# First gated projections in four pieces by contraction, three at once, each behind one conditioning block

## The chip, the cores and the metric

The kernel runs on one core of a Trainium2 chip. The metric is the device time in microseconds. The kernel before took 1514.24 us (median of 3 runs, 1512.15 to 1514.93). All arithmetic is in float32.

## The reference, cut to what matters

Two transformer blocks run one after the other on 256 positions of 1024 features. The change acts at the start of the first. There `s_lat` and `s_ctx` are the silu of two conditioning vectors; their product with `w_ada` gives shift and scale for the 256 positions and for the 256 context positions.

```python
mod_lat = s_lat @ p['w_ada'] + p['b_ada']
mod_ctx = s_ctx @ p['w_ada'] + p['b_ada']
sh_m, sc_m, gt_m, sh_f, sc_f, gt_f = jnp.split(mod_lat[:, None, :], 6, axis=-1)
csh_m, csc_m, ... = jnp.split(mod_ctx, 6, axis=-1)
u_ctx = h_ctx * (1 + csc_m) + csh_m
kv = u_ctx @ w_in[:, K_OFF:G_OFF] + b_in[K_OFF:G_OFF]        # the context's keys and values
u_lat = h_lat * (1 + sc_m) + sh_m
q, k, v, g, glu, gates = split(u_lat @ w_in + b_in)
za, zb = jnp.split(glu, 2, axis=-1)
z = za * jax.nn.sigmoid(zb)
z = depthwise_conv(z, conv_dw, conv_dw_b)                     # 31 taps
...
```

Behind it come retention with rotary positions, the merge of the branches, a layer norm, and a mixture of 32 experts; the second block has window attention, a gated mixer and 16 experts.

## The kernel before

Activations are held with features on the partitions: 8 tiles of 128 x 256. Every projection is a job of TensorE of 32 matmuls, each 128 x 128 by 128 x 256, and reads one weight block of 2048 KB that SyncE loads into one of eight bays; some bays share their memory with activations (bay 3 is `RA`, whose first half is also the context `ctxT`). A job writes one of two accumulator pairs `PP[0]` and `PP[1]`, in turn, and waits until the job before the last has been taken out of its pair (`pair_free`). At the start TensorE makes four conditioning blocks (`ada` 0, 2, 1, 3: a product, a copy by VectorE, a turn into columns, a sum), of which 0 and 1 are the shift and 2 and 3 the scale of all features. Then come the gated projections `glu` 0 to 3 (the first in the order of the contraction), and the keys, queries and values. ScalarE scales the context (`modulate(1, ...)`) and then takes the sigmoid of each `glu` job; VectorE multiplies it out, which frees the pair, and does 16 steps of the convolution after each.

Of the kernel before, what the change touches and what calls it, by code (L numbers as in the profile page):

```python
# [75 lines left out]
ROUNDS = {"mix1": (0, 1, 2), "moe0": (4, 2, 3, 6, 5, 0, 1, 7), "mix2": (0, 1, 2, 4), "moe1": (7, 0, 3, 6, 1, 2, 4, 5)}  # L76


ADA_FIRST = (0, 2, 1, 3)
EARLY_BAYS = (0, 1, 2, 4, 5)  # L80
# [5 lines left out]
def make_jobs():  # L86

    jobs, loads, dense = [], [], 0
    at = dict.fromkeys(ROUNDS, 0)

    def bay_of(phase):
        at[phase] += 1
        if phase == "mix1":
            n = at[phase] - 1
            return EARLY_BAYS[n] if n < len(EARLY_BAYS) else ROUNDS[phase][(n - len(EARLY_BAYS)) % len(ROUNDS[phase])]
        return ROUNDS[phase][(at[phase] - 1) % len(ROUNDS[phase])]

    def experts(n):
        for e in range(EXPERTS[n] - 2):
            for q in range(3):  # L100
                jobs.append(dict(src=f"moe{n}", b=3 * e + q, kind="moe", half=0, w=len(loads), i=len(jobs)))
                loads.append(dict(src=f"moe{n}", b=3 * e + q, bay=bay_of(f"moe{n}")))

    order = (("mix1", (("ada", 4, ["ada"]), ("glu", 4, ["cm8"]), ("k", 2, ["cm8", "cm8c"]),
# [5 lines left out]
    for n, (phase, parts) in enumerate(order):  # L110
        for src, count, kinds in parts:
            first = sum(x["src"] == src for x in loads)
            for b in ADA_FIRST if src == "ada" and not first else range(first, first + count):
                for half, kind in enumerate(kinds):
                    jobs.append(dict(src=src, b=b, kind=kind, half=half, w=len(loads), i=len(jobs), pair=dense % 2, use=dense // 2))
                    dense += src != "ada" or b < 4 or b == 11
                loads.append(dict(src=src, b=b, bay=bay_of(phase)))
        experts(n)
    last_of = {j["w"]: j["i"] for j in jobs}
    for w, x in enumerate(loads):  # L120
        before = [v for v in range(w) if loads[v]["bay"] == x["bay"]]
        x["nth"], x["prev"] = len(before), before[-1] if before else None
    return jobs, {(j["src"], j["b"], j["half"]): j for j in jobs}, loads, last_of


def build(nc, a):
# [3 lines left out]
    with ExitStack() as ctx:  # L130
# [155 lines left out]
        ld_c, ld_vec, ld_rest, ld_x, ld_ctx, ld_wr, ld_glu = (sem(n) for n in ("ld_c", "ld_vec", "ld_rest", "ld_x", "ld_ctx", "ld_wr", "ld_glu"))  # L286
# [60 lines left out]

        def job_wait(eng, j):

            eng.wait_ge(job_done, j["i"] + 1)  # L350
# [22 lines left out]
        def _(sp):  # L373
# [34 lines left out]
            for w in range(4):  # L408
                load(w)
            sp.dma_start(hT[:, :, :], a["xT"]).then_inc(ld_x, 16)  # L410
            for half, done in enumerate((ld_glu, w_full[loads[4]["bay"]])):
                h = slice(half * BLK // 2, (half + 1) * BLK // 2)
                sp.dma_start(bays[loads[4]["bay"]][:, h], a["w_glu"][0, :, h]).then_inc(done, 16)
            sp.dma_start(vec[:, :], a["vec"]).then_inc(ld_vec, 16)
            sp.wait_ge(w_full[loads[2]["bay"]], 16)
            sp.dma_start(row[:, :], a["rows"].partition_broadcast(P)).then_inc(ld_rest, 16)
            sp.dma_start(const[:, :], a["const"]).then_inc(ld_rest, 16)
            load(5)
            sp.dma_start(ctxT, a["ctxT"]).then_inc(ld_ctx, 16)
            for w in range(6, at[0]):  # L420
                if w == 8:
                    sp.dma_start(wr[0][:, :, :], a["wr0"]).then_inc(ld_wr, 16)
                    sp.dma_start(wr[1][:, :, :], a["wr1"]).then_inc(ld_wr, 16)
                load(w)
# [76 lines left out]
        def _(act):  # L501
# [11 lines left out]
            act.wait_ge(u_mod, 1)  # L513
            act.wait_ge(ld_x, 16)
            modulate(0, range(2), hT, uT)
            act.wait_ge(u_mod, 2)
            modulate(0, range(4, 6), hT, uT)
# [5 lines left out]
            for b in range(4):  # L523
                j = J["glu", b, 0]
                job_wait(act, j)
                act.wait_ge(ld_vec, 16)
                for i in range(2):
                    ins = nc.scalar.activation(raw[:, 2 * (b % 2) + i, :], PP[j["pair"]][:, 2 + i, :], ACT.Sigmoid,
                                               bias=col("b_zb", 2 * b + i))
                ins.then_inc(sig_ready, 1)  # L530

            def raw_copy(r, src, b, bias):
# [3 lines left out]
                if r:  # L536
                    act.wait_ge(rope_done, r)
                else:
                    act.wait_ge(pair_free[1], J["glu", 3, 0]["use"] + 1)
# [231 lines left out]
        def _(pe):  # L771
            def job(j, tiles=None, between=None):
# [5 lines left out]
                if kind == "ada":  # L778

                    for k in range(DT):  # L780
                        at, late = 32 * (k % 4), j["b"] - 4
                        x = sT[:, k, 0:32] if late < 0 else sT[:, k, 8 - late:40 - late]
                        ins = pe.matmul(out[at:at + 32, 0:2, :].rearrange("p a n -> p (a n)"), x, W[:, k * 512:(k + 1) * 512],  # L783
                                        start=k < 4 and late <= 0, stop=k >= 4 and late in (-4, -3, -2, -1, 7), tile_position=(0, at))
# [33 lines left out]
            def idle_matmuls(n):  # L818

                for _ in range(n):  # L820
                    pe.matmul(flat(MB[0])[:, 0:P], idle[:, 0:P], idle[:, P:2 * P], start=True, stop=True)
# [14 lines left out]
            def turn_ada(b, nth):  # L836

                pe.wait_ge(ada_kept, nth + 1)
                for c in range(4):
                    ins = pe.matmul(PP[J["ada", b, 0]["pair"]][:, 2, 2 * c:2 * c + 2], adaR[:, nth % 2, c * P:(c + 1) * P],  # L840
                                    pick, start=True, stop=True)
                ins.then_inc(ada_turned, 1)

# [10 lines left out]
            for n, b in enumerate(ADA_FIRST):  # L854
                job(J["ada", b, 0])
                turn_ada(b, n)
                if n < 3:
                    idle_matmuls(5)
            idle_matmuls(6)

            def first_half():
                pe.wait_ge(ld_glu, 16)
                pe.wait_ge(u_ready, 1)
                pe.wait_ge(u_second, 1)

            def second_half():
                w_wait(pe, J["glu", 0, 0]["w"])
                pe.wait_ge(u_ready, 2)
                pe.wait_ge(u_second, 2)
            deep_job(J["glu", 0, 0], uT, {0: first_half, 4: second_half})  # L870
            for b in range(1, 4):
                job(J["glu", b, 0])
            pe.wait_ge(ld_rest, 32)

            for b in range(2):
                job(J["k", b, 0])
                pe.wait_ge(u_ready, 3)
# [374 lines left out]
        def _(dve):  # L1252
# [8 lines left out]
            def modulation(b, nth):  # L1261

                dve.wait_ge(ada_turned, nth + 1)
                j = J["ada", b, 0]
                T = PP[j["pair"]][:, 2, 0:8].rearrange("p (c r) -> p c r", r=2)
                for r in range(2):
                    ins = V_.tensor_tensor(modT[:, r, 4 * b:4 * b + 4], T[:, :, 1 - r], b_ada[:, 4 * b:4 * b + 4], ALU.add)
                evac(j, ins)
                if b in (2, 3):
                    part = modT[:, :, 4 * b:4 * b + 4]  # L1270
                    say(dve, V_.tensor_scalar(part, part, 1.0, None, ALU.add), u_mod, b - 1)
# [20 lines left out]
            def keep_ada(b, nth):  # L1292
                job_wait(dve, J["ada", b, 0])
                if nth >= 2:
                    dve.wait_ge(ada_turned, nth - 1)
                say(dve, V_.tensor_copy(adaR[:, nth % 2, :], PPt[J["ada", b, 0]["pair"]][:, 0, :]), ada_kept, nth + 1)
            for n, b in enumerate(ADA_FIRST):
                keep_ada(b, n)
                modulation(b, n)
            dve.wait_ge(ld_x, 16)  # L1300
            for first in (2, 6):
                for t in (first, first + 1):
                    ins = V_.tensor_scalar(uT[:, t, :], hT[:, t, :], modT[:, 0, 8 + t:9 + t], modT[:, 0, t:t + 1], ALU.mult, ALU.add)
                ins.then_inc(u_second, 1)
# [38 lines left out]
            for b in range(4):  # L1343
                j = J["glu", b, 0]
                dve.wait_ge(sig_ready, b + 1)
                for i in range(2):
                    ins = V_.scalar_tensor_tensor(zpad[:, 2 * b + i, HALO:HALO + L], PP[j["pair"]][:, i, :],
                                                  col("b_za", 2 * b + i), raw[:, 2 * (b % 2) + i, :], ALU.add, ALU.mult)
                evac(j, ins)
# [582 lines left out]
def layout(i):  # L1932
# [6 lines left out]
    d["w_ada"] = blocks(i["w_ada"][0])  # L1939
    d["w_q"], d["w_k"], d["w_v"], d["w_g"], d["w_gates"] = (blocks(w_in[:, s]) for s in (q, k, v, g, gates))  # L1940
    d["w_glu"] = blocks(np.stack([w_in[:, za].reshape(D, 4, 256), w_in[:, zb].reshape(D, 4, 256)], axis=2).reshape(D, 2 * D))
    d["w_ret"] = blocks(i["w_ret_out"][0], 256)
# [56 lines left out]
```

## Time and profile before

| | value |
|---|---|
| median of the runs | 1514.24 us |
| the profiled execution: its own time, its span | 1514.14 us, 1512.3 us |
| busy: PE, PEld, DVE, ACT | 1463.0, 941.3, 490.9, 226.7 us |
| PE busy in 0 to 30, 30 to 60, 60 to 90, 90 to 120 us | 23.20, 30.00, 30.00, 30.00 us |
| granted TensorE clock in each of these | 1.00 |
| DMA, mean busy share in the same four stretches | 0.93, 0.89, 0.45, 0.26 |
| full rate of the DMA queues where they are the limit | 427 GB/s |
| ten idle matmuls at 12.83 us | 1.36 us in all |
| one convolution step on DVE | 485 ns |
| DVE idle before the sum of the first context projection (113.22 us) | 17.62 us |

The span runs from the first to the last instruction; the measured time of the execution is a little longer. PE is TensorE's matmuls, PEld its weight loads, DVE is VectorE, ACT is ScalarE, SPq the queue from which SyncE issues transfers. A float32 matmul shows as two instructions. The granted clock is a share of full speed.

### The profile page before, as it was taken

The page shows a single profiled execution, that of the slowest core. Times are in us where ns is not written, and L with a number is a line of the kernel's source. Part 1 is how long each engine was busy: PE and PEld are TensorE (multiplying, and loading weights), DVE is VectorE, ACT ScalarE, POOL GpSimd, SP SyncE. Part 2 cuts the span into 40 slices and gives each one's busy share as a digit, 9 for nine tenths or more (in the row PEclk, how much of TensorE's full clock was granted, in tenths as well). Part 3 has the DMA queues.
Part 4 walks back from the last instruction along what each step waited for, and adds up shares of the span by engine and source line. Part 5 has one row for each costly group of instructions (what it writes and reads, how often), then busy time and mean ns, then how long its engine had stood idle before and what let it go on. Part 6 is the DMA issues. An engine that isn't in the chain of part 4 may idle for free.

```text
span 1512.3 us, 19230 instructions
## 1 busy us (share of the span) xinstructions
PE 1463.0 (97%) x8282; PEld 941.3 (62%) x8282; DVE 490.9 (32%) x1060; ACT 226.7 (15%) x438; POOL 17.8 (1%) x38
## 2 busy tenths in 40 slices
PE   8999999999999999999999998999999999999996
PEld 6888644564688887555555444445788886455542
DVE  1637866643102135223222121214223252211122
ACT  1210300231213004201111010112121022111011
POOL 0000000000000010000000000000010000000000
PEclk9999999999999999999999999999999999999999
DMA  9623322583434486999999999997564747999985
GB/s 388 271 86 112 112 83 105 184 317 132 156 127 163 169 354 241 371 427 428 427 426 427 428 427 428 428 421 322 144 224 158 281 167 289 429 426 428 427 336 249
DMA packets 36184, 435.42 MB, mean 288 GB/s; under 512 B 4336, under 2 KB 5752, under 8 KB 9736
## 3 DMA queue, kind: packets, MB, share of 16 engines
q1 hardware_dynamic: 33264, 427.89, 69.6%
q0 software_dynamic: 1664, 4.52, 0.8%
q10 hardware_dynamic: 1176, 1.84, 0.8%
q8 instruction: 63, 1.03, 0.3%
q14 instruction: 17, 0.14, 0.0%
HBM read 431.61 MB, written 2.62 MB: 287 GB/s over the span
## 4 chain that ended last, share of the span: by engine, by line
PE 83%; DMA 15%; DVE 1%; issue 1%; ACT 0%; SPq 0%; POOL 0%; DVEq 0%; POOLq 0%
PE PP L794 26%; PE PP L1069 17%; PE PP L805 12%; PE PP L1084 9%; PE MB L1053 5%; DMA ZC<-in_w_moe 5%; PE PP L832 4%; DMA RA<-in_w_moe 2%; DMA ring<-in_w_moe 2%; DMA Vc<-in_w_moe 2%; DMA uT<-in_w_moe 2%; PE PP L1045 1%; DMA Vc<-in_w_ada 1%; PE MB L910 1%; PE PP L783 1%; PE MB L896 1%
## 5 line engine op out<-in xcount | busy, mean ns | idle before, releaser
L794 PE MATMUL PP<-uT,ring 128*128 128x256 f32 x960 | 208.8, 379 | 0.0
L794 PEld LDWEIGHTS PP<-uT,ring 128*128 128x128 f32 x960 | 182.0, 190 | 25.1 <-issue 0.5
L805 PE MATMUL PP<-ring,uT 128*128 128x512 f32 x288 | 125.1, 593 | 0.0
L1335 DVE SCALAR_TENSOR_TENSOR ZC<-ZC,vec 128x256 f32<-128x256 f32 x240 | 116.4, 485 | 8.6
L1069 PE MATMUL PP<-ring,const 128*64 128x256 f32 x992 | 112.1, 380 | 5.1 <-DMA ring<-in_w_moe 4.8
L1053 PE MATMUL MB<-V 64*128 64x512 f32 x400 | 112.4, 640 | 1.7 <-DVE V L1718 0.9
L1697 DVE TENSOR_SCALAR V<-V 128x1 f32<-128x1 f32 x50 | 7.7, 154 | 309.2 <-PE PP L1069 309.2
L1069 PEld LDWEIGHTS PP<-ring,const 128*64 128x64 f32 x992 | 72.2, 137 | 49.0 <-issue 11.6
L805 PEld LDWEIGHTS PP<-ring,uT 128*128 128x128 f32 x288 | 54.4, 190 | 67.6 <-issue 67.6
L1712 DVE SCALAR_TENSOR_TENSOR V<-V 128x256 f32<-128x256 f32 x100 | 48.5, 485 | 108.7 <-PE MB L1053 94.0
L1084 PE MATMUL PP<-ring,const 128*64 128x512 f32 x336 | 76.7, 598 | 0.1
L658 ACT ACTIVATE V<-PP 128x256 f32<-128x256 f32 x50 | 19.2, 383 | 379.3 <-PE PP L1069 379.3
L1069 PE MATMUL PP<-ZC,const 128*64 128x256 f32 x512 | 58.3, 380 | 6.5 <-DMA ZC<-in_w_moe 6.3
L1069 PE MATMUL PP<-RA,const 128*64 128x256 f32 x512 | 58.3, 380 | 4.1 <-DMA RA<-in_w_moe 3.9
L662 ACT ACTIVATE const<-small 128x512 f32 x50 | 31.8, 636 | 168.2 <-PE PP L1069 167.8
L805 PE MATMUL PP<-ring,RA 128*128 128x512 f32 x128 | 55.6, 592 | 0.0
L794 PE MATMUL PP<-Vc,ring 128*128 128x256 f32 x256 | 55.6, 379 | 0.0
L1069 PEld LDWEIGHTS PP<-ZC,const 128*64 128x64 f32 x512 | 36.6, 137 | 29.1 <-DMA ZC<-in_w_moe 9.0
L1069 PEld LDWEIGHTS PP<-RA,const 128*64 128x64 f32 x512 | 36.6, 137 | 28.5 <-DMA RA<-in_w_moe 8.4
L794 PEld LDWEIGHTS PP<-Vc,ring 128*128 128x128 f32 x256 | 48.6, 190 | 6.6
L1084 PEld LDWEIGHTS PP<-ring,const 128*64 128x64 f32 x336 | 22.3, 136 | 47.0 <-issue 45.1
L1053 PEld LDWEIGHTS MB<-V 64*128 64x128 f32 x400 | 30.3, 184 | 30.4 <-issue 30.1
(399 smaller groups left out, 1641.9 us busy)
## 6 DMA issues: line engine op xcount, KB each, us to landing
ring<-in_w_moe SPq DMA_DIRECT2D x54, 2048.0 KB, 18.7
RA<-in_w_moe SPq DMA_DIRECT2D x22, 2048.0 KB, 16.0
ZC<-in_w_moe SPq DMA_DIRECT2D x22, 2048.0 KB, 17.4
KQ<-in_w_moe SPq DMA_DIRECT2D x18, 2048.0 KB, 18.7
Vc<-in_w_moe SPq DMA_DIRECT2D x17, 2048.0 KB, 18.4
extra<-in_w_moe SPq DMA_DIRECT2D x17, 1792.0 KB, 16.5
ring<-in_w_ada SPq DMA_DIRECT2D x11, 2048.0 KB, 8.4
ring<-in_w_gates SPq DMA_DIRECT2D x7, 2048.0 KB, 7.8
```

The lines of the kernel that those rows point to most:

```text
L658: nc.scalar.activation(sg, bank[0][:, 0:L], ACT.Silu).then_inc(m["sg_ready"], 1)
L662: nc.scalar.activation(xs, xsc[:, :, bass.ds(at, SLOTS)], ACT.Copy).then_inc(m["xs_ready"], 1)
L783: ins = pe.matmul(out[at:at + 32, 0:2, :].rearrange("p a n -> p (a n)"), x, W[:, k * 512:(k + 1) * 512], start=k < 4 and late <= 0, stop=k ...
L794: ins = pe.matmul(out[:, c, :], W[:, k * width + at:k * width + at + P], X[:, k, :], start=k == 0, stop=k == K - 1)
L805: ins = pe.matmul(out[:, 2 * t:2 * t + 2, :].rearrange("p a n -> p (a n)"), X[:, k, t * P:(t + 1) * P], W[:, k * 512:(k + 1) * 512], start ...
L832: ins = pe.matmul(out[:, c, :], W[:, k * 512 + c * P:k * 512 + (c + 1) * P], X[:, k, :], start=k == 0 and c % 2 == 0, stop=k == DT - 1 and ...
L896: ins = pe.matmul(out[:, m, :], keys[:, h, m * P:(m + 1) * P], qT[:, h, :], start=True, stop=True)
L1053: ins = pe.matmul(acc[t][g], S[rows, t * P:(t + 1) * P], ys[rows, :], start=first, stop=done == "acc_done", tile_position=(SLOTS * g, 0))
L1069: ins = pe.matmul(bank[q][SLOTS * g:SLOTS * (g + 1), 0:L], x[:, k, :], weights(W, k * 512 + g * 256, 256), start=k == 0, stop=k == DT - 1, ...
L1084: ins = pe.matmul(bank[2][SLOTS * g:SLOTS * (g + 1), :], hts[:, c % 2, SLOTS * (c // 2):SLOTS * (c // 2 + 1)], weights(W, c * D + g * 512, ...
L1335: ins = V_.scalar_tensor_tensor(conv[:, t, :], zpad[:, t, k:k + L], tap, conv[:, t, :], ALU.mult, ALU.add)
L1712: linked(V_.scalar_tensor_tensor(Sk[:, c], placer[:, c], slotcol, weightr[:, c], ALU.is_equal, ALU.mult), k, c + 2)
```

## The change

The weights of `glu` 0, 1 and 2 are laid out anew as four pieces, one for each quarter of the contraction (two feature tiles), each with the columns of all three jobs. The columns of the first 2048 conditioning weights are reordered, so that conditioning block b holds shift and scale of feature tiles 2b and 2b + 1. TensorE makes one conditioning block, and then piece after piece adds its quarter to all three jobs; the product and the turn of the next block stand between them. `glu` 0 and 1 accumulate in the two pairs, `glu` 2 in `MB[2]` and `MB[3]`, and `glu` 3 takes the pair of `glu` 0. The first four conditioning blocks use `MB[0]` and `MB[1]` instead of the pairs. The transfers are issued in another order, with the context behind the third gated job, since the fourth piece lies in bay 3. The bays of the first expert stage are renamed to fit the new count.

```diff
-ROUNDS = {"mix1": (0, 1, 2), "moe0": (4, 2, 3, 6, 5, 0, 1, 7), "mix2": (0, 1, 2, 4), "moe1": (7, 0, 3, 6, 1, 2, 4, 5)}
-ADA_FIRST = (0, 2, 1, 3)
-EARLY_BAYS = (0, 1, 2, 4, 5)
+ROUNDS = {"mix1": (0, 1, 2), "moe0": (4, 0, 3, 6, 5, 1, 2, 7), "mix2": (0, 1, 2, 4), "moe1": (7, 0, 3, 6, 1, 2, 4, 5)}
+PIECES = 4
+EARLY_BAYS = (0, 1, 0, 1, 2, 4, 5, 3)
...
-    order = (("mix1", (("ada", 4, ["ada"]), ("glu", 4, ["cm8"]), ("k", 2, ["cm8", "cm8c"]),
+    order = (("mix1", (("ada", 4, ["ada"]), ("piece", PIECES, []), ("glu", 4, ["cm8"]), ("k", 2, ["cm8", "cm8c"]),
...
             first = sum(x["src"] == src for x in loads)
-            for b in ADA_FIRST if src == "ada" and not first else range(first, first + count):
+            for b in range(first, first + count):
                 for half, kind in enumerate(kinds):
                     jobs.append(dict(src=src, b=b, kind=kind, half=half, w=len(loads), i=len(jobs), pair=dense % 2, use=dense // 2))
-                    dense += src != "ada" or b < 4 or b == 11
-                loads.append(dict(src=src, b=b, bay=bay_of(phase)))
+                    dense += (src != "ada" or b == 11) and (src, b) != ("glu", 2)
+                    if src == "glu" and b < 3:
+                        jobs[-1]["w"] -= 1
+                if src != "glu" or b == 3:
+                    loads.append(dict(src=src, b=b, bay=bay_of(phase)))
+    pieces = [w for w, x in enumerate(loads) if x["src"] == "piece"]
+    last_of |= {w: last_of[pieces[-1]] for w in pieces}
...
+        piece = [w for w, x in enumerate(loads) if x["src"] == "piece"]
+
+        def glu_at(b, c):
+
+            return MB[2 + c // 2][:, c % 2, :] if b == 2 else PP[J["glu", b, 0]["pair"]][:, c, :]
...
             sp.dma_start(lead[:, :], a["lead"]).then_inc(ld_c, 16)
-            for w in range(4):
-                load(w)
-            sp.dma_start(hT[:, :, :], a["xT"]).then_inc(ld_x, 16)
-            for half, done in enumerate((ld_glu, w_full[loads[4]["bay"]])):
-                h = slice(half * BLK // 2, (half + 1) * BLK // 2)
-                sp.dma_start(bays[loads[4]["bay"]][:, h], a["w_glu"][0, :, h]).then_inc(done, 16)
+            load(0)
+            sp.dma_start(hT[:, 0:2, :], a["xT"][:, 0:2, :]).then_inc(ld_x, 16)
+            load(piece[0])
+            load(1)
+            sp.dma_start(hT[:, 2:8, :], a["xT"][:, 2:8, :]).then_inc(ld_xs, 16)
+            load(piece[1])
+            load(2)
+            load(piece[2])
+            load(3)
+            load(piece[3])
             sp.dma_start(vec[:, :], a["vec"]).then_inc(ld_vec, 16)
-            sp.wait_ge(w_full[loads[2]["bay"]], 16)
+            load(8)
             sp.dma_start(row[:, :], a["rows"].partition_broadcast(P)).then_inc(ld_rest, 16)
             sp.dma_start(const[:, :], a["const"]).then_inc(ld_rest, 16)
-            load(5)
+            load(9)
+            job_wait(sp, J["glu", 2, 0])
             sp.dma_start(ctxT, a["ctxT"]).then_inc(ld_ctx, 16)
-            for w in range(6, at[0]):
-                if w == 8:
+            for w in range(10, at[0]):
+                if w == 12:
                     sp.dma_start(wr[0][:, :, :], a["wr0"]).then_inc(ld_wr, 16)
                     sp.dma_start(wr[1][:, :, :], a["wr1"]).then_inc(ld_wr, 16)
                 load(w)
...
-            act.wait_ge(u_mod, 1)
-            act.wait_ge(ld_x, 16)
-            modulate(0, range(2), hT, uT)
-            act.wait_ge(u_mod, 2)
-            modulate(0, range(4, 6), hT, uT)
+            for q in range(PIECES):
+                act.wait_ge(u_mod, q + 1)
+                if q < 2:
+                    act.wait_ge(ld_xs if q else ld_x, 16)
+                modulate(0, [2 * q], hT, uT)
             act.wait_ge(lg_args, 1)
             nc.scalar.activation(lgs[:, 1, :], lgs[:, 0, :], ACT.Exp, scale=-1.0).then_inc(lg_exps, 1)
             act.wait_ge(ld_ctx, 16)
...
+                if b >= 2:
+                    kept = J["glu", b - 2, 0]
+                    act.wait_ge(pair_free[kept["pair"]], kept["use"] + 1)
                 for i in range(2):
-                    ins = nc.scalar.activation(raw[:, 2 * (b % 2) + i, :], PP[j["pair"]][:, 2 + i, :], ACT.Sigmoid,
+                    ins = nc.scalar.activation(raw[:, 2 * (b % 2) + i, :], glu_at(b, 2 + i), ACT.Sigmoid,
...
                 for _ in range(n):
-                    pe.matmul(flat(MB[0])[:, 0:P], idle[:, 0:P], idle[:, P:2 * P], start=True, stop=True)
+                    pe.matmul(flat(MB[3])[:, 0:P], idle[:, 0:P], idle[:, P:2 * P], start=True, stop=True)
...
+            def first_ada(b):
+
+                j = J["ada", b, 0]
+                w_wait(pe, j["w"])
+                for k in range(DT):
+                    at = 32 * (k % 4)
+                    ins = pe.matmul(flat(MB[0])[at:at + 32, :], sT[:, k, 0:32], W_of(j)[:, k * 512:(k + 1) * 512], start=k < 4,
+                                    stop=k >= 4, tile_position=(0, at))
+                ins.then_inc(job_done, 1)
+
+            def turn_ada(b):
+
+                pe.wait_ge(ada_kept, b + 1)
                 for c in range(4):
-                    ins = pe.matmul(PP[J["ada", b, 0]["pair"]][:, 2, 2 * c:2 * c + 2], adaR[:, nth % 2, c * P:(c + 1) * P],
-                                    pick, start=True, stop=True)
+                    ins = pe.matmul(flat(MB[1])[:, 8 * b + 2 * c:8 * b + 2 * c + 2], adaR[:, b % 2, c * P:(c + 1) * P], pick,
+                                    start=True, stop=True)
                 ins.then_inc(ada_turned, 1)
+
+            def glu_piece(q, b):
+
+                if b == 0:
+                    w_wait(pe, piece[q])
+                    pe.wait_ge(u_ready, q + 1)
+                    pe.wait_ge(u_second, q + 1)
+                W = bays[loads[piece[q]]["bay"]]
+                for k in (2 * q, 2 * q + 1):
+                    for c in range(4):
+                        at = (2 * b + k % 2) * 512 + c * P
+                        ins = pe.matmul(glu_at(b, c), W[:, at:at + P], uT[:, k, :], start=k == 0 and c % 2 == 0,
+                                        stop=k == DT - 1 and c % 2 == 1)
+                if q == PIECES - 1:
+                    ins.then_inc(job_done, 1)
...
             pe.wait_ge(zeroed, 1)
             idle_matmuls(18)
             pe.wait_ge(silu_c, 1)
-            for n, b in enumerate(ADA_FIRST):
-                job(J["ada", b, 0])
-                turn_ada(b, n)
-                if n < 3:
-                    idle_matmuls(5)
+            first_ada(0)
+            idle_matmuls(3)
+            turn_ada(0)
             idle_matmuls(6)
-
-            def first_half():
-                pe.wait_ge(ld_glu, 16)
-                pe.wait_ge(u_ready, 1)
-                pe.wait_ge(u_second, 1)
-
-            def second_half():
-                w_wait(pe, J["glu", 0, 0]["w"])
-                pe.wait_ge(u_ready, 2)
-                pe.wait_ge(u_second, 2)
-            deep_job(J["glu", 0, 0], uT, {0: first_half, 4: second_half})
-            for b in range(1, 4):
-                job(J["glu", b, 0])
+            for q in range(PIECES):
+                glu_piece(q, 0)
+                if q + 1 < PIECES:
+                    first_ada(q + 1)
+                glu_piece(q, 1)
+                if q + 1 < PIECES:
+                    turn_ada(q + 1)
+                glu_piece(q, 2)
+            job(J["glu", 3, 0])
             pe.wait_ge(ld_rest, 32)
 
             for b in range(2):
                 job(J["k", b, 0])
-                pe.wait_ge(u_ready, 3)
+                pe.wait_ge(u_ready, PIECES + 1)
                 job(J["k", b, 1])
             job(J["q", 0, 0])
...
+            def modulation(b):
+
+                dve.wait_ge(ada_turned, b + 1)
+                halves = lambda x: x.rearrange("p (s t) -> p s t", s=2)
+                T = flat(MB[1])[:, 8 * b:8 * b + 8].rearrange("p (s c r) -> p s c r", s=2, r=2)
                 for r in range(2):
-                    ins = V_.tensor_tensor(modT[:, r, 4 * b:4 * b + 4], T[:, :, 1 - r], b_ada[:, 4 * b:4 * b + 4], ALU.add)
-                evac(j, ins)
-                if b in (2, 3):
-                    part = modT[:, :, 4 * b:4 * b + 4]
-                    say(dve, V_.tensor_scalar(part, part, 1.0, None, ALU.add), u_mod, b - 1)
+                    ins = V_.tensor_tensor(halves(modT[:, r, 0:16])[:, :, 2 * b:2 * b + 2], T[:, :, :, 1 - r],
+                                           halves(b_ada[:, 0:16])[:, :, 2 * b:2 * b + 2], ALU.add)
+                link(ins)
+                part = modT[:, :, 8 + 2 * b:10 + 2 * b]
+                say(dve, V_.tensor_scalar(part, part, 1.0, None, ALU.add), u_mod, b + 1)
+                if b < 2:
+                    dve.wait_ge(ld_xs if b else ld_x, 16)
+                t = 2 * b + 1
+                V_.tensor_scalar(uT[:, t, :], hT[:, t, :], modT[:, 0, 8 + t:9 + t], modT[:, 0, t:t + 1], ALU.mult, ALU.add
+                                 ).then_inc(u_second, 1)
...
-            def keep_ada(b, nth):
+            for b in range(4):
                 job_wait(dve, J["ada", b, 0])
-                if nth >= 2:
-                    dve.wait_ge(ada_turned, nth - 1)
-                say(dve, V_.tensor_copy(adaR[:, nth % 2, :], PPt[J["ada", b, 0]["pair"]][:, 0, :]), ada_kept, nth + 1)
-            for n, b in enumerate(ADA_FIRST):
-                keep_ada(b, n)
-                modulation(b, n)
-            dve.wait_ge(ld_x, 16)
-            for first in (2, 6):
-                for t in (first, first + 1):
-                    ins = V_.tensor_scalar(uT[:, t, :], hT[:, t, :], modT[:, 0, 8 + t:9 + t], modT[:, 0, t:t + 1], ALU.mult, ALU.add)
-                ins.then_inc(u_second, 1)
+                say(dve, V_.tensor_copy(adaR[:, b % 2, :], flat(MB[0])), ada_kept, b + 1)
+                modulation(b)
             dve.wait_ge(ld_vec, 16)
...
-                    ins = V_.scalar_tensor_tensor(zpad[:, 2 * b + i, HALO:HALO + L], PP[j["pair"]][:, i, :],
+                    ins = V_.scalar_tensor_tensor(zpad[:, 2 * b + i, HALO:HALO + L], glu_at(b, i),
                                                   col("b_za", 2 * b + i), raw[:, 2 * (b % 2) + i, :], ALU.add, ALU.mult)
-                evac(j, ins)
+                if b == 2:
+                    link(ins)
+                else:
+                    evac(j, ins)
...
-    d["w_ada"] = blocks(i["w_ada"][0])
+    first = np.arange(2 * D).reshape(2, 4, 256).transpose(1, 0, 2).ravel()
+    d["w_ada"] = blocks(np.concatenate([i["w_ada"][0][:, first], i["w_ada"][0][:, 2 * D:]], axis=1))
...
+    d["w_piece"] = d["w_glu"][0:3].reshape(3, P, PIECES, 2, 512).transpose(2, 1, 0, 3, 4).reshape(PIECES, P, -1)
```

## Rows read from the trace of the kernel before

**Rows 1.** Timeline of 0 to 70 us: start, duration, engine, line, operation.

```profile
1.10 6.31 PE L821 MATMUL MB<-V 128*128 128x128 f32 x36 [1.10 <-POOL V L465]
...
9.11 1.92 PE L783 MATMUL PP<-ring,sT 128*32 128x512 f32 x16 [1.71 <-DMA ring<-in_w_ada]
...
11.91 1.05 PE L840 MATMUL PP<-lead,small 128*128 128x2 f32 x8 [0.88 <-DVE small L1296]
...
29.99 14.05 PE L832 MATMUL PP<-uT,KQ 128*128 128x256 f32 x64
...
45.25 4.04 ACT L510 ACTIVATE RA<-RA,modT 128x256 f32<-128x256 f32 x8 [6.85 <-DMA RA<-in_ctxT]
...
51.59 0.88 DVE L1347 SCALAR_TENSOR_TENSOR ZC<-PP,vec,small 128x256 f32<-128x256 f32 x2 [9.24 <-ACT small L528]
```

**Rows 2.** Chain of waits of 0 to 420 us, in order: start, duration, piece.

```profile
44.05 124.32 PE PP L794 x576
```

**Rows 3.** Transfers issued in 0 to 110 us: size, median time to landing.

```profile
ring<-in_w_k SPq DMA_DIRECT2D x2, 2048.0 KB, 7.6
```

More of the change, by code:

```diff
@@ L284, in build @@
         lg = lgs[:, 5, :]
-        ld_c, ld_vec, ld_rest, ld_x, ld_ctx, ld_wr, ld_glu = (sem(n) for n in ("ld_c", "ld_vec", "ld_rest", "ld_x", "ld_ctx", "ld_wr", "ld_glu"))
+        ld_c, ld_vec, ld_rest, ld_x, ld_ctx, ld_wr, ld_xs = (sem(n) for n in ("ld_c", "ld_vec", "ld_rest", "ld_x", "ld_ctx", "ld_wr", "ld_xs"))
         w_full = [sem(f"w_full{i}") for i in range(BAYS)]
@@ L538, in raw_copy @@
                 else:
-                    act.wait_ge(pair_free[1], J["glu", 3, 0]["use"] + 1)
+                    last = J["glu", 3, 0]
+                    act.wait_ge(pair_free[last["pair"]], last["use"] + 1)
                 for i in range(4):
@@ L781, in job @@
                         at, late = 32 * (k % 4), j["b"] - 4
-                        x = sT[:, k, 0:32] if late < 0 else sT[:, k, 8 - late:40 - late]
-                        ins = pe.matmul(out[at:at + 32, 0:2, :].rearrange("p a n -> p (a n)"), x, W[:, k * 512:(k + 1) * 512],
-                                        start=k < 4 and late <= 0, stop=k >= 4 and late in (-4, -3, -2, -1, 7), tile_position=(0, at))
+                        ins = pe.matmul(out[at:at + 32, 0:2, :].rearrange("p a n -> p (a n)"), sT[:, k, 8 - late:40 - late],
+                                        W[:, k * 512:(k + 1) * 512], start=k < 4 and late == 0, stop=k >= 4 and late == 7,
+                                        tile_position=(0, at))
                 elif kind in ("cm8", "cm8c", "cm4", "cm16"):
@@ L834, in deep_job @@
                 ins.then_inc(job_done, 1)
-            def turn_ada(b, nth):
-                pe.wait_ge(ada_kept, nth + 1)
+            def first_ada(b):
[8 more added lines that the diff above has]
+                pe.wait_ge(ada_kept, b + 1)
                 for c in range(4):
-                    ins = pe.matmul(PP[J["ada", b, 0]["pair"]][:, 2, 2 * c:2 * c + 2], adaR[:, nth % 2, c * P:(c + 1) * P],
-                                    pick, start=True, stop=True)
+                    ins = pe.matmul(flat(MB[1])[:, 8 * b + 2 * c:8 * b + 2 * c + 2], adaR[:, b % 2, c * P:(c + 1) * P], pick,
+                                    start=True, stop=True)
                 ins.then_inc(ada_turned, 1)
+            def glu_piece(q, b):
[11 more added lines that the diff above has]
+                    ins.then_inc(job_done, 1)
             def turn_late():
@@ L1259, in _ @@
             dve.wait_ge(ld_c, 16)
[L1261 to L1265, printed above, removed]
+            def modulation(b):
+                dve.wait_ge(ada_turned, b + 1)
+                halves = lambda x: x.rearrange("p (s t) -> p s t", s=2)
+                T = flat(MB[1])[:, 8 * b:8 * b + 8].rearrange("p (s c r) -> p s c r", s=2, r=2)
                 for r in range(2):
-                    ins = V_.tensor_tensor(modT[:, r, 4 * b:4 * b + 4], T[:, :, 1 - r], b_ada[:, 4 * b:4 * b + 4], ALU.add)
-                evac(j, ins)
-                if b in (2, 3):
-                    part = modT[:, :, 4 * b:4 * b + 4]
-                    say(dve, V_.tensor_scalar(part, part, 1.0, None, ALU.add), u_mod, b - 1)
+                    ins = V_.tensor_tensor(halves(modT[:, r, 0:16])[:, :, 2 * b:2 * b + 2], T[:, :, :, 1 - r],
[8 more added lines that the diff above has]
+                                 ).then_inc(u_second, 1)
             def late_modulation():
```

## The prediction

> Where the change acts, TensorE sets the time: from 44.05 us it is one unbroken chain [rows 2], so whatever this engine gains or loses there should reach the end.
>
> What is gained. Before, the first gated projection waits for the last conditioning block and starts at 29.99 us; each of the first three takes about 13.8 us, so the third ends near 71.7 [rows 1, 2]. After, one conditioning block is enough. Its weights land at 9.11; product, turn, sum and scaling bring the first piece to about 14.4. From there TensorE has three projections (41.4), three conditioning products of 1.92, three turns of about 1.0 and a wait of half a microsecond for the second block's weights [rows 1]: 65.1, or 6.6 us earlier.
>
> What is lost. The context (ctxT) shares a buffer with the fourth piece, so its load is now issued only when the third projection is done, near 65.1. A 2048 KB load takes 7.6 us [rows 3]; with 427 GB/s of the page the 1024 KB take about 5.2, so it lands at 70.3. ScalarE still scales the context before its first sigmoid: from 45.25 to the end of VectorE's product at 52.47 is 7.2 us [rows 1], which gives 77.5. The fourth projection no longer has a free accumulator; it takes the first's, and must wait for that product. So it starts at 77.5, not 71.7: 5.8 us late. VectorE's convolution steps start some 25 us later, but the next projections absorb that, as each lasts 13.8 us against about 9 us of steps and VectorE idles 17.6 us before the first context projection's sum.
>
> TensorE stands still for 12 us. Its first 36 idle matmuls took 6.31 us [rows 1], where ten later ones took 1.36: about 1.4 us lost after a standstill, which I add once. Sum: -6.6 + 12.4 + 1.4 = +7.2.
>
> The strongest way to the other side: the context's load, alone in its queue, and its scaling hide behind the tail of the pieces, so that the fourth projection starts at once; then the 6.6 us stay gained and the time is 1507.6 us.
>
> I predict 1521.4 us, range 1518.0 to 1524.5; faster by over 0.2% 5%, within 0.2% 6%, slower by over 0.2% 89%.

## The result and the profile after

| | before | after |
|---|---|---|
| median (lowest to highest), us | 1513.20 (1511.63 to 1514.93) | 1524.09 (1520.42 to 1527.10) |
| runs | 4 | 4 |
| profiled execution: own time, span, us | 1514.14, 1512.3 | 1520.42, 1518.6 |
| PE busy, us | 1463.0 | 1461.0 |
| PE busy in 60 to 90 us | 30.00 | 17.89 |
| granted clock in 60 to 90 us | 1.00 | 0.83 |

The ratio is 1.0072 (95% interval 1.0059 to 1.0085): the change makes the kernel about 10.9 us slower. The profiled execution after is the fastest of its four, so its span shows only 6.3 us of that.

The timeline after (start, duration, engine, line, operation), the first two lines answering to the conditioning product of [rows 1], the others to the context's scaling and VectorE's product there:

```profile
9.49 1.92 PE L862 MATMUL MB<-ring,sT 128*32 128x512 f32 x16 [1.52 <-DMA ring<-in_w_ada]
...
19.69 1.92 PE L862 MATMUL MB<-ring,sT 128*32 128x512 f32 x16 [1.18 <-DMA ring<-in_w_ada]
...
66.61 0.33 SPq L435 DMA_DIRECT2D RA<-in_ctxT  x1
...
71.33 4.04 ACT L526 ACTIVATE RA<-RA,modT 128x256 f32<-128x256 f32 x8 [15.96 <-DMA RA<-in_ctxT]
75.38 1.28 ACT L547 ACT_TABLE_LOAD   x1
...
77.66 0.88 DVE L1382 SCALAR_TENSOR_TENSOR ZC<-PP,vec,small 128x256 f32<-128x256 f32 x2 [18.34 <-ACT small L547]
...
78.69 29.32 PE L814 MATMUL PP<-uT,ring 128*128 128x256 f32 x128 [12.11 <-DVE ZC L1382]
```

Read it upward. The fourth gated projection starts at 78.69, after 12.11 us of idle TensorE, released by VectorE's product. That product had waited for ScalarE's sigmoid, the sigmoid for the scaling of the context, the scaling for its transfer, and the transfer is issued at 66.61, when the third projection is done. `glu` 0 itself was done some 7 us before that.

The waits of TensorE after, over the whole span (total, times, longest). The first has no counterpart before. The wait for the conditioning weights was 2.2 us in all before (1.7 and 0.5), and four waits for VectorE's copy of a conditioning block, 3.5 us in all, are gone; the others up to 420 us are as they were.

```profile
PE PP L814 <- DVE ZC L1382: 12.1, 1, 12.1
...
PE MB L862 <- DMA ring<-in_w_ada: 2.7, 2, 1.5
```

The chain after, where [rows 2] has one piece from 44.05 on. The 448 matmul instructions behind the wait take 98.39 us. The last line is the first two `g` jobs, behind retention; its start serves as a mark well past the change:

```profile
66.61 4.69 DMA RA<-in_ctxT
71.83 3.53 ACT RA L526 x7
...
78.69 98.39 PE PP L814 x448
...
347.40 27.57 PE PP L825 x64
```

The same mark in the chain before; the difference of the two starts is the shift that the change has caused by then, 8.7 us:

```profile
338.69 27.57 PE PP L805 x64
```

TensorE by stretches after (length, busy time and number of instructions of PE, PEld, DVE, ACT, POOL, then granted clock, DMA share, GB/s). The clock falls while TensorE stands still, to 0.50, the lower of the two levels (1.2 GHz), and is back at 1.00 only in the last stretch, some 3 us after work resumed:

```profile
66.00:70.00 4.00, 0.58 (x3) 0.18 (x1) 0.00 (x0) 0.00 (x0) 0.00 (x0) 1.00 0.60 195
...
74.00:78.00 4.00, 0.00 (x0) 0.00 (x0) 0.34 (x1) 3.97 (x8) 0.00 (x0) 0.50 0.31 131
78.00:80.00 2.00, 1.31 (x3) 1.17 (x4) 1.89 (x5) 1.08 (x3) 0.00 (x0) 0.50 0.05 12
80.00:82.00 2.00, 2.00 (x7) 1.59 (x7) 1.86 (x5) 0.00 (x0) 0.00 (x0) 0.59 0.00 0
82.00:84.00 2.00, 2.00 (x11) 1.77 (x10) 1.86 (x5) 0.00 (x0) 0.00 (x0) 1.00 0.00 0
```

The context's transfer after, among those issued in 0 to 110 us (size, time to landing), beside the 7.6 us of [rows 3]:

```profile
RA<-in_ctxT SPq DMA_DIRECT2D x1, 1024.0 KB, 4.7
```

Why the profiled spans differ by 6.3 us and not by the 8.7 of the mark, 2.4 us less: between the last projections of the second block and its experts the clock dips in both traces, and in the one before it dips later (0.78 in 1240 to 1250 us), onto more of the matmuls that follow. The chain before and the chain after, at the same 32 matmul instructions:

```profile
1239.37 3.78 PE PP L1045 x16
1243.15 2.44 PE MB L1045 x16
```

```profile
1247.82 2.60 PE PP L1084 x16
1250.42 1.79 PE MB L1084 x16
```

That is 6.22 against 4.39 us, 1.8 us more in the trace before, of the 2.4. I take it for the draw of one execution and not for an effect of the change: the depth and the place of this dip differ from trace to trace, and in two of the eight of this study, one of them of the changed kernel itself, the granted clock stays at 1.00 there. No run tests it further.

One more thing differs early on. Between the first conditioning block and the first piece now go the first 256 KB of the positions, 2 KB for each partition. The stretch of 8 to 10 us before, and the same after:

```profile
8.00:10.00 2.00, 0.89 (x9) 0.37 (x13) 0.00 (x0) 0.00 (x0) 0.00 (x0) 1.00 1.05 451
```

```profile
8.00:10.00 2.00, 0.51 (x8) 0.27 (x12) 0.00 (x0) 0.00 (x0) 0.00 (x0) 1.00 0.91 233
```

The transfers move 233 GB/s there instead of 451, and 208 to 238 GB/s in the other traces of kernels with pieces. No run changes this transfer by itself, so that it is the cause is not shown.

### The profile page after: what moved, and what is told of

The parts are those of the page before. It is cut to its first block, busy times and chain, and to the rows that moved or that the text cites. A ratio compares the mean times of both kernels' runs of the same rounds, so it can differ in the third digit from the quotient of the medians.

```text
span 1518.6 us, 19182 instructions
## 1 busy us (share of the span) xinstructions
PE 1461.0 (96%) x8258; PEld 938.6 (62%) x8258; DVE 491.3 (32%) x1062; ACT 226.8 (15%) x438; POOL 17.8 (1%) x38
## 4 chain that ended last, share of the span: by engine, by line
PE 84%; DMA 13%; DVE 1%; ACT 1%; issue 0%; SPq 0%; POOL 0%; DVEq 0%; POOLq 0%; ACTq 0%
PE PP L814 24%; PE PP L1108 18%; PE PP L825 12%; PE PP L1123 9%; PE MB L1092 5%; DMA ZC<-in_w_moe 5%; PE PP L852 3%; DMA RA<-in_w_moe 2%; DMA ring<-in_w_moe 2%; DMA Vc<-in_w_moe 2%; PE PP L884 2%; PE PP L1084 1%; DMA ring<-in_w_ada 1%; PE MB L949 1%; PE PP L802 1%; PE MB L884 1%
## 5 line engine op out<-in xcount | busy, mean ns | idle before, releaser
L814 PE MATMUL PP<-uT,ring 128*128 128x256 f32 x832 | 182.7, 381 | 12.1 <-DVE ZC L1382 12.1
L814 PEld LDWEIGHTS PP<-uT,ring 128*128 128x128 f32 x832 | 158.7, 191 | 34.6 <-issue 13.0
L1108 PEld LDWEIGHTS PP<-ring,const 128*64 128x64 f32 x992 | 72.2, 137 | 49.5 <-issue 12.1
```

Of the source, the lines that this page charges most:

```text
L814: ins = pe.matmul(out[:, c, :], W[:, k * width + at:k * width + at + P], X[:, k, :], start=k == 0, stop=k == K - 1)
L1108: ins = pe.matmul(bank[q][SLOTS * g:SLOTS * (g + 1), 0:L], x[:, k, :], weights(W, k * 512 + g * 256, 256), start=k == 0, stop=k == DT - 1, ...
```

## The experiments

### The context freed from the fourth piece, and the order on ScalarE turned

First run, `e1_context_free`: the fourth piece goes into memory that nothing uses this early (bay 7, in two parts), and the context is loaded ahead of the first `k` weights without any wait.

```diff
-EARLY_BAYS = (0, 1, 0, 1, 2, 4, 5, 3)
+EARLY_BAYS = (0, 1, 0, 1, 2, 4, 5, 7)
...
+                if x["bay"] == 7 and x["src"] == "piece":
+                    for h in (slice(0, 1536), slice(1536, 3072)):
+                        sp.dma_start(bay[0][:, h], s[x["b"], :, h]).then_inc(w_full[7], 16)
+                    return
...
+            sp.dma_start(ctxT, a["ctxT"]).then_inc(ld_ctx, 16)
             load(9)
-            job_wait(sp, J["glu", 2, 0])
-            sp.dma_start(ctxT, a["ctxT"]).then_inc(ld_ctx, 16)
...
+                W = W[0] if isinstance(W, tuple) else W
```

> The changed kernel, with the fourth piece in the memory of bay 7 (which nothing uses this early), so that the context no longer shares a buffer with it and is loaded right behind the constants. Theory (the late context, through ScalarE's order, holds the first accumulator pair and so the fourth gated projection): the 12.1 us wait of TensorE on VectorE's product vanishes, the fourth gated projection starts near 66.6 us instead of 78.7 and at the full granted clock, and the kernel takes 1508 us (1505 to 1511), below the kernel before. Rival (the pieces, the new order of the transfers or the renamed bays of the expert stage cost the time, and the wait only shows it): the wait goes, but the kernel stays above 1513 us.

Second run, `e2_sigmoid_first`: the buffer and the late load stay; ScalarE takes two sigmoids first.

```diff
-            act.wait_ge(ld_ctx, 16)
-            modulate(1, range(DT), ctxT, ucT)
...
             for b in range(4):
+                if b == 2:
+                    act.wait_ge(ld_ctx, 16)
+                    modulate(1, range(DT), ctxT, ucT)
```

> The changed kernel, where ScalarE takes the first two sigmoids before it scales the context; the context still shares its buffer with the fourth piece and is loaded as late. Theory (what holds TensorE is the order on ScalarE, not the late load by itself): the first pair comes free near 62 us, the fourth gated projection starts near 66.6 us, and the kernel takes 1508 us (1505 to 1511). Rival (the late load of the context costs by itself, as the context is wanted by the keys of the context or its transfer disturbs the weights): 1513 us or more, with a wait of TensorE at the first context projection near 94 us.

The first took 1509.92 us (10 runs, 1506.94 to 1512.93; ratio to before 0.9982, interval 0.9972 to 0.9991), the second 1509.77 (10 runs, 1506.12 to 1512.96; 0.9984, 0.9974 to 0.9993), beside 1512.65 before (19 runs). Both lie in the expected 1505 to 1511. The wait of 12 us is gone in both. The chain of the first, and that of the second, from the start of the fourth projection on:

```profile
68.86 96.69 PE PP L817 x448
...
335.88 27.57 PE PP L828 x64
```

```profile
66.42 96.69 PE PP L815 x448
...
333.44 27.57 PE PP L826 x64
```

Either remedy alone turns 11 us of loss into nearly 3 of gain. So the late load costs nothing by itself, and the shared buffer neither; the loss needs both, the late load and ScalarE scaling the context ahead of the sigmoid that frees the first pair. The rivals, pieces, transfers and bays, stay in both kernels, which are faster than the one before, so they do not make the loss. But the start differs, 68.86 against 66.42, although the two programs are the same up to the second conditioning block, where the traces part. The timeline of the first at the second conditioning block, and the stretches of the same kernel:

```profile
20.32 2.72 PE L865 MATMUL MB<-ring,sT 128*32 128x512 f32 x16 [2.07 <-DMA ring<-in_w_ada]
```

```profile
18.00:20.00 2.00, 0.25 (x2) 0.00 (x0) 0.00 (x0) 0.00 (x0) 0.00 (x0) 1.00 1.00 407
20.00:22.00 2.00, 1.68 (x16) 0.42 (x16) 0.00 (x0) 0.00 (x0) 0.00 (x0) 0.83 1.03 439
22.00:24.00 2.00, 2.00 (x11) 0.85 (x4) 0.69 (x1) 0.00 (x0) 0.00 (x0) 0.50 1.04 442
24.00:26.00 2.00, 2.00 (x9) 1.75 (x8) 0.00 (x0) 0.00 (x0) 0.00 (x0) 0.82 1.00 428
```

Here the second block's weights come 0.8 us later than in the second run, whose line is next, and the clock falls behind the wait; there it did not fall. The medians of ten runs are equal all the same: the profiled execution of the first kernel is its slowest (1512.93 us), that of the second its fastest (1506.12).

```profile
19.53 1.92 PE L863 MATMUL MB<-ring,sT 128*32 128x512 f32 x16 [1.16 <-DMA ring<-in_w_ada]
```

### The change again, and the standstill filled

On the same chip as these two ran the changed kernel unaltered, and the changed kernel with idle matmuls in the long wait.

> The changed kernel unaltered, on the same chip as the three others, as their yardstick. Theory: 1520 to 1525 us, with the wait of 12.1 us; its runs lie further apart than those of the kernel before if chance falls of the clock elsewhere are behind that.

It took 1523.65 us (4 runs, 1522.85 to 1526.17; ratio 1.0084, 1.0067 to 1.0100). Its four runs lie 3.3 us apart, the 19 of the kernel before 4.4, so the wider spread that was expected does not show here. Its waits of TensorE, its two first conditioning blocks, its chain, and its clock behind the second block:

```profile
PE PP L814 <- DVE ZC L1382: 12.3, 1, 12.3
PE MB L862 <- DMA ring<-in_w_ada: 4.5, 2, 2.5
```

```profile
9.28 1.92 PE L862 MATMUL MB<-ring,sT 128*32 128x512 f32 x16 [2.46 <-DMA ring<-in_w_ada]
...
20.34 2.83 PE L862 MATMUL MB<-ring,sT 128*32 128x512 f32 x16 [2.07 <-DMA ring<-in_w_ada]
```

```profile
81.17 99.35 PE PP L814 x448
...
350.85 27.57 PE PP L825 x64
```

```profile
22.00:24.00 2.00, 2.00 (x10) 0.81 (x3) 0.69 (x1) 0.00 (x0) 0.00 (x0) 0.50 1.08 461
```

So the longer of the two waits for weights, 2.5 us, is the one ahead of the first block, and 2.1 us the one ahead of the second. The same kernel starts its fourth projection at 78.69 in one trace and at 81.17 in the other. The mark is 12.2 us late here and 8.7 there; the medians lie 10.9 and 11.0 us above the kernel before, between the two.

```diff
+            idle_matmuls(42, at=0)
             job(J["glu", 3, 0])
```

> The changed kernel with 42 idle matmuls ahead of the fourth gated projection, so that TensorE is busy for 11.4 of the 12.1 us for which it has to wait; the wait itself stays. Theory (of the loss, 1.5 us are the halved clock behind the standstill): the granted clock stays at 1.00 between 70 and 82 us, the fourth gated projection and the one behind it take 27.6 us instead of 29.1, and the kernel is 1.5 us faster than the changed one. Rival (the clock costs nothing or falls for another reason): the granted clock still shows 0.5 near 78 us, and the time is unchanged.

It took 1523.27 us (4 runs, 1519.91 to 1525.55; ratio 1.0068, 1.0052 to 1.0085), which does not differ from the unaltered one. The expectation of 1.5 us missed, because the fill was too short: its 42 idle matmuls (84 instructions) took 9.5 us and not 11.4, since one took 0.23 us in this long row and not the 0.27 of a row of five. The waits and the stretches of this kernel show 2.8 us of standing still left over, and the clock at 0.50 behind them all the same.

```profile
PE PP L814 <- DVE ZC L1383: 2.8, 1, 2.8
```

```profile
78.00:80.00 2.00, 0.30 (x3) 0.11 (x1) 0.00 (x0) 1.99 (x4) 0.00 (x0) 1.00 0.00 0
...
82.00:83.00 1.00, 1.00 (x4) 0.82 (x3) 0.96 (x2) 0.00 (x0) 0.00 (x0) 0.50 0.00 0
```

On the price of the clock this run is inconclusive.

### The late context alone, in the kernel before

```diff
             load(5)
-            sp.dma_start(ctxT, a["ctxT"]).then_inc(ld_ctx, 16)
             for w in range(6, at[0]):
                 if w == 8:
+                    job_wait(sp, J["glu", 1, 0])
+                    sp.dma_start(ctxT, a["ctxT"]).then_inc(ld_ctx, 16)
```

> The kernel before, with one edit: the context is loaded only when the second gated projection is done (57.9 us in its profile). No pieces, no other order of the weights. Theory (a late context alone makes the loss, as ScalarE scales it before it frees the first pair): the third gated projection waits for VectorE's product as the fourth did in the changed kernel; load 4.7 us and 7.2 us to the end of the product make a wait of 12 us, and 1.7 to 2.7 us of halved clock come on top, so 1526 to 1528 us. Rival (the loss needs the pieces: their order, their accumulators or the bays): below 1516 us.

It took 1525.80 us (4 runs, 1525.46 to 1528.86; ratio 1.0085, 1.0070 to 1.0101), beside 1513.51 before, 0.2 us under the expected 1526 to 1528. Its timeline repeats that of the changed kernel step by step, one projection earlier:

```profile
57.92 0.33 SPq L422 DMA_DIRECT2D RA<-in_ctxT  x1
...
62.76 4.04 ACT L511 ACTIVATE RA<-RA,modT 128x256 f32<-128x256 f32 x8 [24.15 <-DMA RA<-in_ctxT]
...
69.09 0.88 DVE L1348 SCALAR_TENSOR_TENSOR ZC<-PP,vec,small 128x256 f32<-128x256 f32 x2 [26.53 <-ACT small L529]
70.12 30.26 PE L795 MATMUL PP<-uT,ring 128*128 128x256 f32 x132 [12.23 <-DVE ZC L1348]
```

The loss needs nothing of the pieces. In its chain the mark is 14.0 us late:

```profile
70.12 112.27 PE PP L795 x512
...
352.72 27.57 PE PP L806 x64
```

512 instructions at the 0.2158 us of [rows 2] are 110.5 us; they took 112.27. So 12.2 us are the wait and 1.8 the clock behind it.

### Both waits of the changed kernel filled

```diff
                 glu_piece(q, 0)
+                if q == 0:
+                    idle_matmuls(7)
...
+            idle_matmuls(54, at=0)
             job(J["glu", 3, 0])
```

> The changed kernel with 7 idle matmuls behind the first piece of the first gated projection, where TensorE waits 1.2 to 2.5 us for the second conditioning block, and 54 ahead of the fourth gated projection, so that TensorE stands still in neither place. Theory (part of the loss is the granted clock, halved behind both standstills): the granted clock stays at 1.00 from 14 to 30 us and from 70 to 90 us, the fourth projection starts near 78.7 us in every execution instead of 78.7 or 81.2, and the kernel takes 1520 us (1518.5 to 1521.5), against 1523.7 to 1524.1. Rival (the spread of the start has another cause, as the transfers): the start still comes near 81.2 us in the profile, and the time stays at 1523 or more.

It took 1520.05 us (5 runs, 1518.62 to 1522.61; ratio 1.0040, 1.0026 to 1.0054). The second block's weights came late again, as the timeline shows, yet the clock stayed, as the stretches show. The time lies in the expected 1518.5 to 1521.5; the fourth projection starts 0.7 us later than the expected 78.7:

```profile
17.91 1.73 PE L841 MATMUL MB<-V 128*128 128x128 f32 x14
...
20.34 1.92 PE L862 MATMUL MB<-ring,sT 128*32 128x512 f32 x16 [0.70 <-DMA ring<-in_w_ada]
```

```profile
22.00:24.00 2.00, 2.00 (x12) 1.63 (x9) 0.69 (x1) 0.00 (x0) 0.00 (x0) 1.00 1.07 455
...
80.00:82.00 2.00, 2.00 (x11) 1.77 (x10) 1.86 (x5) 0.17 (x1) 0.00 (x0) 1.00 0.03 8
```

```profile
79.36 96.93 PE PP L814 x448
...
346.62 27.57 PE PP L825 x64
```

The second block starts at 20.34 as in the repeated kernel, the third projection ends at 67.23 instead of 68.90, the fourth starts at 79.36 instead of 81.17, and the 448 instructions take 96.93 us instead of 99.35. Of these 1.8 and 2.4 us, 1.7 and 2.4 go with the clock; the last 0.1 us is in the way of the context. The mark of every trace, against 338.69 before (the profiled execution with both waits filled is the slowest of its five runs):

| kernel | mark, us | shift | median minus that of before |
|---|---|---|---|
| changed, first trace | 347.40 | +8.7 | +10.9 |
| changed, second trace | 350.85 | +12.2 | +11.0 |
| changed, long wait filled in part | 350.08 | +11.4 | +10.6 |
| changed, both waits filled | 346.62 | +7.9 | +6.5 |
| before, context late | 352.72 | +14.0 | +12.3 |
| changed, context free | 335.88 | -2.8 | -2.7 |
| changed, sigmoids first | 333.44 | -5.3 | -2.9 |

## Why the prediction was right, and where its sum was off

The prediction was 1521.4 us, slower by 7.2; measured were 1524.09 and 1513.20, slower by 10.9 (ratio 1.0072, 1.0059 to 1.0085). The direction, the mechanism and the range (1518.0 to 1524.5) held; the sum was 3.7 us too small. That the time itself fell inside the range was in part luck: the kernel before took 1513.20 us beside it, 1.0 us less than the 1514.24 from which the forecast counted, and 10.9 us on top of 1514.24 would be 1525.1, above the range.

**The main cause.** The time is lost in one wait of 12.1 us of TensorE ahead of the fourth gated projection. The fourth piece of weights occupies the context's buffer until the third projection is done (66.61 us); only then is the context loaded (4.7 us), ScalarE scales it (4.04) and loads the table of the sigmoid (1.28) before it takes its first sigmoid, and VectorE's product, which frees the accumulator that the fourth projection wants, ends at 78.5. With the fourth piece in other memory and the context loaded early, and with two sigmoids put ahead of the context's scaling instead, the kernel took 1509.9 and 1509.8 us: either edit removes the wait, and both end below the 1512.65 of the kernel before. The late context put alone into the kernel before gave the loss without any piece: a wait of 12.2 us, and 1525.8 us beside 1513.5.

**That the first three projections end 6.6 us earlier (65.1 instead of 71.7).** This term was the one that was mis-sized. In the first trace of the changed kernel they end at 66.6, 5.1 us earlier, in a second one at 68.9, only 2.8. So the fourth projection starts 7.0 or 9.5 us late, where 5.8 were forecast. The step that failed is "a wait of half a microsecond for the second block's weights". With one conditioning block ahead of the first piece, TensorE reaches the second block before its weights, and waits 1.2 us in the first trace and 2.1 in the second, with no idle matmuls in between. Of the 1.5 us by which the first trace is late against the forecast (66.6 instead of 65.1), 0.7 are this wait, 0.4 the later start of the first piece (14.8 instead of 14.4), and the rest the work itself. Of the 3.8 us of the second trace, 1.6 are the wait and 1.7 the clock, a cost that the sum did not have here: the granted clock fell to 0.50 behind the wait (22 to 24 us), and what followed ran at half speed for about 3 us. Seven idle matmuls in that gap kept it at 1.00 in the one trace of them: the third projection then ended at 67.2 instead of 68.9, with the weights landing equally late. How the half microsecond can come about: the 3840 KB issued between the first block's weights and the end of the second's take 9.2 us at 427 GB/s, which lets the second block land near 18.3 us (an estimate). It landed between 19.5 and 20.3 us in the traces, and in 8 to 10 us the transfers moved 233 GB/s in the first of them, where the kernel before had 451. The section on HAM oscillation of "TensorE: Matmul & The Clock Gate" in the Trainium skill describes a matmul kernel that waits about 3 to 5 us for the next slice of an operand and goes on at the lower clock. The second trace agrees as to the lower clock (0.50), but here a wait of 2.1 us came ahead of it, and the measured wait is the one to go by.

**That the fourth projection waits, from 65.1 to 77.5.** 12.4 us were forecast, 12.1 and 12.3 measured: the transfer took 4.7 and 4.9 us where 5.2 were estimated from a larger one, the rest from the context's landing to the end of the product 7.2 as read from the trace before. A long chain forecast from durations of the same instructions in the same kernel was good to 0.3 us. That the scaling goes ahead of a sigmoid that could have run 7 us before the load was even issued is the order of ScalarE's program; the Trainium skill ("TensorE: Matmul & The Clock Gate", on the architecture of the array) calls the queues of ScalarE and VectorE strictly first in, first out, and the trace agrees: ScalarE idles 15.96 us in front of the scaling, and the sigmoid's input is ready for about the last 11.6 of them.

**That a standstill costs 1.4 us once.** The 448 instructions behind it took 98.4 and 99.4 us, 96.9 when the standstill was filled: 1.5 to 2.4 us. The term was right in kind, a little small, and it was added once where in some executions it is paid twice. With idle matmuls in both waits the changed kernel took 1520.05 us (ratio 1.0040, 1.0026 to 1.0054), 6.5 us more than the kernel before beside it, where the unaltered one took 10.9 and 11.0 us more: about 4 us of the loss are the clock at the two places together, the rest is the wait less the gain.

**That VectorE's late convolution is absorbed.** Right: up to 420 us TensorE has no other new wait, and VectorE's idle time ahead of the first context projection's sum shrinks from 17.6 to 7.5 us.

**The way to the other side** was that the context hides behind the pieces and 6.6 us stay gained, 1507.6 us. With the wait taken away the gain was 2.7 to 2.9 us in the medians (5.3 us in the one trace whose clock did not fall at the start), so it too was priced too high, by the same term.

What stays open: how often the clock falls at the second block, and why its weights land late. The trace shows one execution of each kernel; the clock fell in three of the five traces of kernels with pieces and an unfilled gap, and the runs of the changed kernel spread over 1520.4 to 1527.1 us, which fits two outcomes without proving them.

## What to carry to other kernels

When weights move into a buffer that another tensor shares, follow that tensor to its first reader and then along the reader's program order: what stands behind it on the same engine is delayed as well, even if it needs nothing of it, and an accumulator that it frees is enough to stop TensorE. The remedy can be as small as the order of two operations on ScalarE. And where a change starts TensorE earlier against a stream of weights, price the new waits for weights twice, as time and as clock, and fill them.

## What the runs showed of the hardware

In three traces a wait of TensorE of 2.1 to 2.5 us ahead of the second conditioning block, between stretches of full work, was followed by the lower clock (0.50 in 22 to 23 us in each), while waits of 1.2 us at the same place in two others were not; the instructions ahead of the wait were the same. The length of a wait alone does not decide: in two of the three traces TensorE had already waited 2.4 and 2.5 us ahead of the first block, up to 9.3 us, and the granted clock stayed at 1.00 there, with the block's product at the usual 1.92 us (2.7 and 2.8 us behind the later wait). After the long standstill the clock was back about 3 to 5 us after work resumed, at a price of 1.5 to 2.4 us. A fill of small idle matmuls that ended 2.8 us too early did not save it (0.50 in 82 to 83 us); one that lasted to the end did. An idle matmul (two instructions) here takes 0.22 us in a long row (54 in 12.1 us), and 0.27 in a row of five (1.36 us). The same block of weights, behind the same transfers, landed between 19.5 and 20.3 us from one execution to the next, and TensorE waited for it each time.
